# Output projection and LN1 with features on partitions; the next group's LayerNorm beside the recurrence

### What does this kernel compute?

```python
h = layer_norm(x, ln_in_g, ln_in_b)                       # D_MODEL = 2048
p = h @ w_in                                              # attention columns and RWKV columns
att = band_attention_prompt(q, k, v, sinks)               # window 128, chunks of 64
o, wkv_last = wkv7_scan(r, decay, k, v, -kk, kk * a, wkv0)  # RWKV-7 delta-rule state
rw_out = (head_norm(o) + bonus) * g
m = concatenate([att, rw_out]) @ w_out                    # 2048 x 2048
h = layer_norm(ALPHA * h + m, ln1_g, ln1_b)
f = (gelu(gate) * val) @ w_down                           # [gate; val] = causal_dwconv3(h @ w_up)
h = layer_norm(ALPHA * h + f, ln2_g, ln2_b)
```

### What was edited?

The output projection is turned round: W_out comes as 16 tiles of 128 columns through the mixer's slots `wsl`, and the result has features on partitions. DVE adds `ALPHA * h` into `Zt`, DVE sums over features in `zs1`, ACT squares, POOL sums the squares, PE forms mean and mean square with a matrix of 1/2048, and DVE, POOL and ACT normalise. Group 1 has no `out` stage: its 32 sample columns and 2 halo columns are kept and go through group 2's as a second block of 34 columns. The load, the statistics and the normalisation of the next group's token tiles become thread L of the rounds, from round 66 on; group 3's transposes stand between the tiles of group 2's output projection. In the solve DVE's sum into `WT` now goes before ACT's copy from the same bank. Memory is laid out anew (`Osb1` over the temporaries, `xt` and five `xnb` over the stored units of half 0).

```diff
 # order of weight tiles through the four slots wsl: W_out's 16 tiles follow the mixer's in groups 2 and 3
-RW_LOADS = [(gi, t) for gi in range(NG) for _, _, t in tile_names(gi)]
+RW_LOADS = [x for gi in range(NG) for x in [(gi, t) for _, _, t in tile_names(gi)] + ([(gi, NRW + f) for f in range(16)] if gi >= 2 else [])]
...
@@ rounds(gi)
+    pre = {}
+    if gi < NG - 1:
+        for n in range(len(tiles_of(gi + 1))):
+            for j in range(3):
+                pre[66 + 6 * n + (0, 1, 3)[j]] = ("L", n, j)
...
-    w_outd = din("w_out", [4, 128, 16, 512])
+    w_outd = din("w_out", [16, 128, 16, 128])
...
+def x_free_at(gi):
+        return [("pS", gi, 0, NCH - 1)] + ([("pO", gi, 0, NCH - 1)] if gi >= 1 else [])
+def temps_free(gi):
+        u = units_of(gi)[-1]
+        return [("XVb", gi, u), ("AR0", gi, u)] + ([("bon", gi, u), ("pbn", gi, u)] if gi >= 1 else [])
+def blocks(gi):
+        return [(0, GT)] + ([(GT, TX)] if gi == 2 else [])
...
@@ pe_program
+        def transposes(gi, kc):
+            pb, free = GP.take(("hp", gi, kc))
+            for w in s.need("pe", *[("xnb", gi, n) for n in range(4)], *free): pe.wait_ge(*w)
+            for n in range(4):
+                r_ = mm(pb[:, n * 128:(n + 1) * 128], xnb[n][:, kc * 128:(kc + 1) * 128], identb, True, True)
+            r_.then_inc(*s.inc("pe_done", ("hp", gi, kc)))
...
-            if gi == 0:
+            if gi < 2:
                 continue
             begin(prev)
-            for blk in range(4):
-                for w in s.need("pe", ("wos", gi, blk)): pe.wait_ge(*w)
-                for (c0, rows, idx) in out_tiles_of(gi):
...
-                    for kc in range(16):
-                        mm(pb[:rows, 0:512], mixT[:, kc, c0:c0 + rows], wos[blk % 2][:, kc, :], kc == 0, False)
-                    for j in range(4):
-                        r_ = mm(pb[:rows, j * 128:(j + 1) * 128], hT[:, blk * 4 + j, c0:c0 + rows], aidentb, False, j == 3)
-            for k_, (c0, rows, idx) in enumerate(out_tiles_of(gi)):
-                transposes(ring, ("xnb1", gi, k_), xnb1[k_ % 2], rows, ("l1T", gi, k_))
+            for f in range(16):
+                q = RW_AT[(gi, NRW + f)]
+                for bi, (c0, n) in enumerate(blocks(gi)):
...
+                    for kc in range(16):
+                        r_ = mm(pb[:, 0:n], wsl[q % NWB][:, kc, :], mixT[:, kc, c0:c0 + n], kc == 0, kc == 15)
+                if gi == 2 and f >= 2:
+                    transposes(3, f - 2)
+            if gi == 2:
+                transposes(3, 14)
+                transposes(3, 15)
+            for bi, (c0, n) in enumerate(blocks(gi)):
...
+                mm(pm[:, 0:n], onesM[:], zs1[:, c0:c0 + n], True, True)
+                mm(p2[:, 0:n], onesM[:], zs2[:, c0:c0 + n], True, True).then_inc(*s.inc("pe_done", ("mo1", gi, bi)))
...
@@ act_program
+        def features(gi, kc):
...
+            act.activation(hT[:, kc, 0:GT], GP.at(("hp", gi, kc))[:, :], AF.Identity, bias=vec[:, V_LNB + kc:V_LNB + kc + 1],
+                           scale=vec[:, V_LNG + kc:V_LNG + kc + 1]).then_inc(*s.inc("act_done", ("rd", ("hp", gi, kc)), ("hT", gi, kc)))
...
                 if 1 <= k < nlev:
-                    for w in s.need("act", ("B", k) + K): act.wait_ge(*w)
+                    for w in s.need("act", ("B", k) + K, *([("T", k - 1) + K] if k >= 2 else [])): act.wait_ge(*w)
                     act.copy(WT[k % 2][:, :, 0, 0:C], ...
...
+            for f in range(16):
+                for w in s.need("act", ("zr", gi, f), *([("zs2", gi, f - 2)] if f >= 2 else [])): act.wait_ge(*w)
+                act.activation(zsq[f % 2][:, 0:w_], Zt[f][:, 0:w_], AF.Square).then_inc(*s.inc("act_done", ("zq", gi, f)))
+                if gi == 2 and f >= 2:
+                    features(3, f - 2)
...
+            act.activation(zrs[:, 0:w_], zrs[:, 0:w_], AF.Ln, bias=LN_EPS, scale=1.0).then_inc(*s.inc("act_done", ("zln", gi)))
+            act.activation(zrs[:, 0:w_], zrs[:, 0:w_], AF.Exp, scale=-0.5).then_inc(*s.inc("act_done", ("zrs", gi)))
+            for f in range(16):
+                dst = h1o[:, f, 0:w_] if gi == 2 else h1T[:, f, 2 + GT:2 + 2 * GT]
+                for w in s.need("act", ("zn1", gi, f)): act.wait_ge(*w)
+                act.activation(dst, Zt[f][:, 0:w_], AF.Identity, bias=vec[:, V_L1B + f:V_L1B + f + 1], ...
...
@@ dve_program
                 if 2 <= k <= nlev + 1:
-                    for w in s.need("dve", ("B", k) + K, ("T", k - 2) + K, *([("W", k) + K] if k < nlev else [])): dve.wait_ge(*w)
+                    for w in s.need("dve", ("B", k) + K, ("T", k - 2) + K): dve.wait_ge(*w)
...
+            for f in range(16):
+                for bi, (c0, n) in enumerate(blocks(gi)):
...
+                    r_ = dve.scalar_tensor_tensor(Zt[f][:, c0:c0 + n], h_, ALPHA, GP.at(("op", gi, f, bi))[:, 0:n], ALU.mult, ALU.add)
...
+                    r_ = dve.tensor_tensor(zs1[:, 0:w_], zs1[:, 0:w_], Zt[f][:, 0:w_], ALU.add)
...
+            mine = [f for f in range(16) if f % 4 != 3]
+            # each of mine: z = z - zmu, then z = z * zrs
...
@@ pool program
-            load_wos(gi, 0)
-            load_wos(gi, 1)
...
+            if gi == 2:
+                load_wab(3, 0)
+                load_wab(3, 1)
+            for f in range(16):
+                load_rw(RW_AT[(gi, NRW + f)] + NWB)
...
+                    r_ = pool.tensor_tensor(zs2[:, 0:w_], zs2[:, 0:w_], zsq[f % 2][:, 0:w_], ALU.add)
+            for f in range(3, 16, 4):
+                pool.tensor_tensor(z, z, zmu[:, 0:w_], ALU.subtract).then_inc(*s.inc("pool_done", ("zc1", gi, f)))
+                pool.tensor_tensor(z, z, zrs[:, 0:w_], ALU.mult).then_inc(*s.inc("pool_done", ("zn1", gi, f)))
...
@@ sp program
+            if gi == 0:
+                before = [("xnb", gi, n - 2)] if n >= 2 else []
+            else:
+                before = [("xnb", gi, n - 1)] if n else x_free_at(gi - 1)
```

More of the change, by code:

```diff
@@ L63 @@
 NCH = 8
+TX = TS + 2
 OUTW = 448
@@ L70 @@
 KS = 768
-X0 = 78000
+X0 = 78048
 ZN = 41056
@@ L372, in build @@
+        AR, W41, K4, Tt, VT = [], [], [], [], []
+        for i in range(8):
+            for lst, nm, shape in ((W41, "W41_", [128, NCH, 64]), (K4, "K4_", [128, NCH, 2, 64]), (Tt, "Tt", [128, NCH, 64]), (VT, "VT", [128, NCH, 3, 64]), (AR, "AR", [128, NCH, 2, 64])):
+                if i == 0 and nm == "AR":
+                    x_free = room[0]
+                lst.append(sb(nm + str(i), shape, BF16, a))
+            if i == 3:
+                x_high = room[0]
         top_x = room[0]
     with ExitStack() as a:
-        Osb1 = sb("Osb1", [128, 4, GT], F32, a)
+        upto("x_free", x_free, a)
@@ L376, in build @@
+        xnb = [sb("xnb%d" % i, [128, D], BF16, a) for i in range(5)]
+        xt = [sb("xt0", [128, D], F32, a)]
+        assert room[0] <= x_high, (room[0], x_high)
     with ExitStack() as a:
[L377 to L395, removed]
@@ L396, in build @@
-        upto("x_middle", X0 + ZN, a)
-        wab = [sb("wab%d" % i, [128, 16, 256], BF16, a) for i in range(2)]
-        xnb = [sb("xnb%d" % i, [128, D], BF16, a) for i in range(2)]
+        qtok = sb("qtok", [128, 5, 1024], BF16, a)
+        ktok = sb("ktok", [128, 5, 128], F32, a)
+        vtok = sb("vtok", [128, 5, 128], F32, a)
+        ktb = sb("ktb", [128, 5, 128], BF16, a)
+        qT = sb("qT", [128, 8, TGM], BF16, a)
+        cst_t = sb("cs_t", [128, 5, 128], F32, a)
+        tA = sb("ropeA", [128, 256], F32, a)
@@ new lines, in build @@
+        tB = sb("ropeB", [128, 256], F32, a)
+        pT = [sb("pT%d" % i, [128, 2, 512], BF16, a) for i in range(2)]
+        dsum = sb("dsum", [128, 256], F32, a)
+        assert room[0] <= x_high, (room[0], x_high)
+        upto("x_middle", x_high, a)
+        wab = [sb("wab%d" % i, [128, 16, 256], BF16, a) for i in range(2)]
+        h1o = sb("h1o", [128, 16, TM], BF16, a)
+        assert room[0] <= top_x, (room[0], top_x)
+    with ExitStack() as a:
+        zsq = [sb("zsq%d" % i, [128, TM], F32, a) for i in range(2)]
+        zs1, zs2, zmu, zrs = [sb(nm, [128, TM], F32, a) for nm in ("zs1", "zs2", "zmu", "zrs")]
+        onesM = sb("onesM", [128, 128], F32, a)
+        assert room[0] <= x_free, (room[0], x_free)
@@ L431, in build @@
     with ExitStack() as a:
-        xt = [sb("xt%d" % i, [128, D], F32, a) for i in range(2)]
-        wos = [sb("wos%d" % i, [128, 16, 512], BF16, a) for i in range(2)]
-        assert max(room[0], top_y, top_f) <= 212700, (room[0], top_y, top_f)
+        Osb1 = sb("Osb1", [128, 4, GT], F32, a)
+    with ExitStack() as a:
+        upto("y_ffn", slots_f, a)
+        Zt = [sb("Zt%d" % f, [128, TM], F32, a) for f in range(16)]
+        top_z = room[0]
+    with ExitStack() as a:
+        upto("y_first", slots_f, a)
+        ck = sb("ck", [128, 128], F32, a)
+        cv_ = sb("cv", [128, 128], F32, a)
+        ckb = sb("ckb", [128, 128], BF16, a)
+    with ExitStack() as a:
+        upto("y_last", top_y - 8192, a)
+        xt.append(sb("xt1", [128, D], F32, a))
```

(143 more changed lines are left out.)

182 lines of the change are left out of this document (100 added, 82 removed).

### What does the profiler show before the change?

One profiled execution on the slowest core, in us unless ns is written; L12 is line 12 of the kernel. 1 busy time (PEld: TensorE's weight loads), 2 busy tenths in 40 slices (PEclk: granted clock), 3 DMA queues, 4 the chain that ended last, 5 costly groups with the idle time before them and its releaser, 6 DMA issues.

```text
span 3146.3 us, 60318 instructions; the slowest of 8 cores (3118.4 to 3146.3 us)
## 1 busy us (share of the span) xinstructions
PE 2343.8 (74%) x23560; PEld 1399.3 (44%) x23560; DVE 1424.3 (45%) x3119; ACT 1056.5 (34%) x1944; POOL 464.9 (15%) x585
## 2 busy tenths in 40 slices
PE   1784366667347778748277877587999999999995
PEld 1443233445133244423242445234666666666663
DVE  3453433344044455521554555215666314666547
ACT  3662324443031255411412544214333101333214
POOL 0432012231000133200001332000000010000100
PEclk9885667775667688768576987587999999999997
DMA  4322422220811232226122330182444445444734
GB/s 103 60 42 46 96 43 47 49 43 8 154 50 27 41 61 50 36 55 106 57 43 40 57 54 9 37 158 43 73 73 70 63 74 88 74 75 70 117 49 142
DMA packets 63143, 203.23 MB, mean 65 GB/s; under 512 B 12208, under 2 KB 21328, under 8 KB 57328
## 3 DMA queue, kind: packets, MB, share of 16 engines
q0 software_dynamic: 41952, 166.41, 31.1%
q1 hardware_dynamic: 20912, 32.96, 3.2%
HBM read 354.01 MB, written 11.74 MB: 116 GB/s over the span
## 4 chain that ended last, share of the span: by engine, by line
PE 61%; DVE 12%; ACT 9%; DMA 7%; issue 7%; POOL 2%; DVEq 0%; SPq 0%; ACTq 0%; POOLq 0%
PE pIPb L491 10%; PE pIPa L491 10%; PE pPS L491 8%; PE pVB L491 8%; PE pR L491 5%; PE pVA L491 5%; DMA wos<-w_out 4%; PE pVC L491 4%; PE pVB L492 3%; PE pR L492 3%; PE pVA L492 2%; DVE st L1210 2%; DMA wab<-w_att 2%; PE pPS L492 1%; DVE hT L1202 1%
## 5 line engine op out<-in xcount | busy, mean ns | idle before, releaser
L491 PE MATMUL pIPb<-hT,wsl 128*128 128x512 bf16 (+1 forms) x784 | 201.8, 411 | 5.8 <-DVE mixT L1312 5.3
L491 PE MATMUL pIPa<-hT,wsl 128*128 128x512 bf16 (+1 forms) x784 | 197.1, 404 | 5.3 <-DVE mixT L1312 3.2
L1434 DVE TENSOR_TENSOR WT<-pVB,WT 128x512 bf16<-128x512 f32 (+1 forms) x131 | 89.5, 683 | 198.0 <-ACT WT L1038 182.8
L491 PE MATMUL pVB<-h1T,wsl 128*128 128x354 bf16 (+1 forms) x1056 | 164.1, 312 | 0.0
L492 PE MATMUL pVB<-WT,Lk 64*64 64x128 bf16 (+2 forms) x3152 | 118.8, 222 | 46.0 <-DVE WT L1434 44.4
L1632 POOL DMA_DIRECT2D wsl<-w_rw x98 | 57.1, 583 | 611.9 <-PE pIPa L491 246.0
L1640 POOL DMA_DIRECT2D wsl<-w_up x88 | 46.5, 532 | 585.2 <-PE pPS L491 137.7
L1035 ACT CAST Lk<-pVA 128x512 bf16<-128x512 f32 (+1 forms) x164 | 94.9, 578 | 105.7 <-PE pVA L492 105.7
L491 PEld LDWEIGHTS pIPb<-hT,wsl 128*128 128x128 bf16 x784 | 76.1, 110 | 116.0 <-issue 64.9
L491 PEld LDWEIGHTS pVB<-h1T,wsl 128*128 128x128 bf16 x1056 | 102.0, 97 | 56.7
L491 PEld LDWEIGHTS pIPa<-hT,wsl 128*128 128x128 bf16 x784 | 74.6, 109 | 110.7 <-issue 57.3
(11 more groups left out here) (524 smaller groups left out, 5348.7 us busy)
## 6 DMA issues: line engine op xcount, KB each, us to landing
wsl<-w_rw POOLq DMA_DIRECT2D x98, 512.0 KB, 5.2
wsl<-w_up POOLq DMA_DIRECT2D x88, 512.0 KB, 6.2
wos<-w_out POOLq DMA_DIRECT2D x12, 2048.0 KB, 22.4
wsl<-w_dn POOLq DMA_DIRECT2D x64, 352.0 KB, 5.2
xt<-xseq SPq DMA_DIRECT2D x16, 1024.0 KB, 7.4
wab<-w_att POOLq DMA_DIRECT2D x15, 1024.0 KB, 10.6
y_main<-R SPq DMA_DIRECT2D x16, 352.0 KB, 2.8
h1T<-w_dn POOLq DMA_DIRECT2D x12, 352.0 KB, 17.5
```

The costliest lines, as they stand in the source:

```text
L491: return pe.matmul(out, lhsT, rhs, start=start, stop=stop)
L1434: dve.tensor_tensor(dst, c3(RINGS["VB"].at(("B", k) + K)[:, :], NCH)[:, :, 64:64 + C], WT[(k - 1) % 2][:, :, 1, 0:C], ALU.add).then_inc(*s ...
```

### What were the times without the change?

| what | value |
|---|---|
| time, median of 3 runs | 3151.44 us (3148.0 to 3381.97) |
| the profiled execution: its time, and the span of the page | 3147.85 us, 3146.3 us |
| busy: PE, DVE, ACT, POOL | 74%, 45%, 34%, 15% |
| channel mixer, 2170 to 3146 us | PE busy 939.04 of 976 us, clock 0.98 |
| the recurrent stage of group 2, 1060 to 1415 us | PE busy 253.75 of 355 us, clock 0.79 |
| 795 to 890 us | PE busy 26.25 of 95 us, clock 0.64, 135 GB/s |
| `wsl<-w_rw` in the list of transfers | 98 of them, 512.0 KB each as bfloat16, 5.2 us to landing |
| `wos<-w_out` | 12 of them, 2048.0 KB each, 22.4 us |
| `wab<-w_att` | 15 of them, 1024.0 KB each, 10.6 us |
| `xt<-xseq` | 16 of them, 1024.0 KB each, 7.4 us |
| `st<-xt` (DVE, four statistics of one token tile) | 2.39 us in the chain |
| `xnb<-xt` (ACT, one token tile) | 2.10 us in the chain |
| `WT` on DVE, line 1434 | x131, 683 ns each, idle before them 198.0 us, of it 182.8 for `ACT WT L1038` |

### What was predicted before the run?

The prediction took the seams between recurrent stages, where engines work one after another and PE waits, to bound the kernel. Its terms, 40 + 115 + 70 + 28 + 7 - 45 = 215 us saved, gave 2,935 us, range 2,880 to 3,010.

### Did it help?

The edit saved 7.9% of the run time.

| | before | after |
|---|---|---|
| time, median | 3151.76 us (4 runs) | 2903.19 us (4 runs) |
| ratio, with its 95% interval | | 0.9206 (0.9179 to 0.9233) |
| profiled execution: its time, span | 3147.85 us, 3146.3 us | 2902.76 us, 2901.2 us |
| busy: PE, DVE, ACT, POOL | 74%, 45%, 34%, 15% | 78%, 49%, 35%, 19% |
| mean granted clock, slowest core | 0.817 | 0.841 |

248.6 us went, 7.9%; the forecast was 2,935 us (2,880 to 3,010).

A forecast was written before the change was run, and what follows sets the result against it.

The forecast's parts named there:

- Seam after group 1: Output stage and LayerNorm from 800 to 925 us: about 10 us left for the first attention block, 115 us go.
- Ends of groups 2 and 3: Group 2's end falls from 219 to 150 us, group 3's from 121 to 93: 70 and 28 us go.
- the same tail: After W_out's tiles at group 3's end: moments and normalisation as at group 2's end, about 30 us there.
- The narrow block of 34 columns: Group 1's 34 extra columns come back in group 2 as some 16 us, included in the 70 us there.
- The LayerNorm beside the recurrence: 13 token tiles with 2.39 us on DVE, 2.10 us on ACT and small steps, half hidden: 35 us lost.
- a first load of x that comes late: Beside the recurrence, the first load of x comes a little late: 10 us lost.
- Seam before group 1: From the load of x at 315 us to the first projection at 359 us: about 40 of 44 us go.
- W_out's waits before the change: Between recurrent stages PE waits for W_out's large blocks, 33.88 us in one piece.
- Start of the kernel: The start gains some 7 us.
- The order of the solve: Copies after DVE's sum: no term in the sum; in the unfavourable case 0.68 us at each of 131 levels, 90 us.
- the strongest case against: Solve's copies cost 90 us, 13 token tiles unhidden 75, W_out transfers at 8 us a tile 70: about 3,150 us, not faster.

### Why the prediction held, and which steps missed

The cause of the gain is that work left the seams between the recurrent stages: by the two traces the seams, the attention stages and the ends of groups 2 and 3 got 257.8 us shorter, while the recurrent stages, which now hold the next group's LayerNorm, got only 9.9 us longer. At the ends of groups 1 to 3 PE stood still for W_out for 108.6 us before and for 5.4 us after. Undone one at a time in the changed kernel, its parts cost 79.0 us (the next group's LayerNorm work put behind the recurrence, one run), 62.4 us (the output stage of group 1 put back), 17.5 us (no tile of W_out loaded ahead) and 17.2 us (the old order of two reads in the solve). They are not the whole 248.6 us: the seams into group 3 and into the channel mixer lost 69.4 and 27.4 us by the trace. At the latter the projection itself went from 83.7 to 59.7 us, with PE's time without W_out from 24.2 to 2.1 us, and the rest from 37.5 to 34.1 us. What the small weight tiles, the transposes between them and the new LN1 are each worth was not tested, but for the four tiles ahead.

- Seam after group 1: forecast 115 us for dropping its output stage and moving the LayerNorm. The trace has 113.9, and group 2's attention gives back 4.5, as its weights are no longer loaded under the LayerNorm: its first two blocks begin 20.6 and 18.6 us apart where they began 18.8 and 16.7 us apart. Right. Put back alone, the output stage costs 62.4 us and the LayerNorm 39.0 us at this seam.
- Ends of groups 2 and 3: forecast 70 and 28 us, traced 69.4 and 27.4. The sums came out right with wrong terms. I took W_out's 16 tiles at 5 to 5.5 us each, bound by transfers, because a tile takes 5.2 us from issue to landing. PE took them at 3.45 us each at the end of group 3 (4.1 in group 2, with the narrow block and the transposes) and hardly waited. In group 2 the tiles took 71 us where I had 80 to 88, but 39 us went from there to the first attention block that had to wait, and 39 from there to the end of the projections, where I had 30 and 30; and what that block waited for, 18.1 us, was DVE and not its weights. At the end of group 3 I had the 16 tiles and the same tail make 93 us; 16 tiles of 5.2 and a tail of 30 are 113. The trace has 59.7 and 34.1, 93.8 together. That both sums fit is luck. The narrow block of 34 columns cost 0.4 us a tile, 6 us in all, where I had 16.
- The LayerNorm beside the recurrence: forecast 35 us, and 10 for a first load of x that comes late. With the work moved behind the recurrence, the rounds of groups 0, 1 and 2 get 16.1, 11.4 and 14.9 us shorter, 42.4 in all; with a quarter of the work in place the kernel gains 28.2 us. Right in size; the two terms were not measured apart. At the end of group 0 the chain runs through four loads of x in a row (7.06, 4.78, 4.69 and 4.80 us), each issued only when the tile before it is normalised, as group 1's tiles pass through one buffer: there the work beside the recurrence sets its end. Placed behind, the same work, with its loads, takes 127.5 us at the seams.
- Seam before group 1: forecast 40 us of 44. The trace has 47.0 of 57.2, and 4.6 more in the attention stage. The row I began at, a transfer of x of 15.40 us at 315 us, is the load of the second tile; the recurrence had ended at 301.90, with the load of the first. The starting row was not the stage's end, and the chain a few rows earlier shows it.
- W_out's waits before the change: I read the transfer of 33.88 us in the chain as time in which PE waits in one piece. PE took the first block inside it (822.61 to 827.8 us) and stood still for 24.3, 6.6, 19.3 and 4.3 us before the four blocks.
- Start of the kernel: forecast a gain of 7 us, traced a loss of 2.7. The tiles still pass through two buffers, so the chain holds two loads of x (5.84 and 5.08 us), and the transposes now wait for all four.
- The order of the solve, in which DVE's sum now goes before ACT's copy: counted as nothing in the sum and as 90 us of loss in the strongest case against. It gains 17.2 us with the LayerNorm beside it, and 26.7 with it behind. This is the largest part of the 34 us by which the forecast gain fell short: I had the recurrent stages 45 us longer, and they got 9.9 longer. The wait I feared is there (PE's idle time before the product that reads the copy rose from 29.5 to 71.5 us), but DVE's idle time that ended with ACT's copy was 182.8 us before, and the profile page of the kernel before has that row. In group 1 the rounds shorten by 14.7 to 16.2 us of about 370, in group 3 by 3.0 to 5.2. Before the change DVE's sum stood still for ACT's copy for 63.0 us in group 1 and for 40.9 in group 3, and 592 of group 1's 864 projection matmuls are only 32 or 65 columns wide, where all of group 3's have 512. That the solve has less PE work beside it there, and so hides less, is read from these rows and was not tested.

The clock does not explain the recurrent stages: the granted clock of group 1's rounds is 0.71 before and after, that of group 3's 0.81, and in groups 0 and 2 it fell from 0.79 to 0.77 and from 0.81 to 0.79. The whole kernel's rose from 0.817 to 0.841 as idle stretches with a low clock went (795 to 890 us before: 0.64).

Why the two reads take turns at all: DVE's sum and ACT's copy read one bank of PSUM, and in either order the second waits for the first's semaphore. The Trainium skill, page "PSUM — Partial Sum Buffer", section "PSUM bank collisions raise a hardware error", says that two of the engines on the same bank and partitions at once is an error, reads against reads included. No run here had both at once, so the traces can't confirm it; they show only what the turn costs.

### What carries over to other kernels?

Find the true end of a stage before a seam is priced: go back in the chain until the stage's own instructions appear, since the first long wait may be the second of its kind. Where two engines must take turns on a buffer, look at which of them stands still for the other and try that one first (here DVE before ACT), and undo the order alone to see its worth. Take a transfer's pace from how closely tiles follow one another, not from its time to landing. And take what an engine lost to a transfer from that engine's own idle time: in the chain a transfer is as long as it took, also where the engine worked beside it.

### What did the runs show of the hardware?

The last step of LN1 is shared between DVE (12 tiles) and POOL (4). Its instructions in the changed kernel, at the end of group 2 (duration min, median, max, first and last start):

```profile
L1628 DVE TENSOR_TENSOR Zt<-Zt,zmu x12: 715/716/1867, 1331.3 to 1353.5; 128x546 f32<-128x546 f32 x12
L1632 DVE TENSOR_TENSOR Zt<-Zt,zrs x12: 716/716/1865, 1333.3 to 1354.8; 128x546 f32<-128x546 f32 x12
L1853 POOL TENSOR_TENSOR Zt<-Zt,zmu x4: 1343/1822/1831, 1330.9 to 1341.7; 128x546 f32<-128x546 f32 x4
L1855 POOL TENSOR_TENSOR Zt<-Zt,zrs x4: 1545/1636/1642, 1333.1 to 1343.7; 128x546 f32<-128x546 f32 x4
```

While POOL works, one DVE instruction takes up to 1.87 us; alone it takes 0.72. DVE, with two such instructions a tile, needs 3.57 us a tile for three tiles (their first instructions start at 1335.13, 1338.70 and 1342.27 us) and 1.28 us afterwards. By these rows DVE alone would need an estimated 16 x 1.28 = 20.5 us, and the shared work took from 1333.3 to 1355.5 us: by this estimate POOL's share bought nothing. The Trainium skill, page "SBUF — State Buffer", section "Terms", calls the port pair of DVE and GpSimd exclusive, held for the whole instruction; this trace agrees, with 0.72 against 1.87 us. A kernel with all 16 tiles on DVE wasn't tried.

The long transfer of W_out at the end of group 3 meets other transfers that begin when the recurrence ends. The transfers issued from 1811 to 1842 us in the changed kernel (KB each, median us to landing):

```profile
wsl<-w_out POOLq DMA_DIRECT2D x7, 512.0 KB, 10.3
h1T<-h_d SPq DMA_DIRECT2D x1, 2048.0 KB, 10.3
pwkv<-S_p SPq DMA_DIRECT2D x1, 256.0 KB, 11.9
```

A tile of W_out takes 10.3 us here where the page's median is 6.8, and one took 11.96. That the reload of `h1T` and the state's stores are the cause is read from their timing; delaying them wasn't tried. There is a rival: with group 1's output stage put back, twelve tiles landed a median 10.4 us after their issue with no such reload beside them, only other weights of the same queue. So tiles that are asked for close together land later as well, and follow at 3.1 us each even so.
